# Token tile 2 of the expert sums: from PE and DVE to GpSimd and indirect DMA

### Which function is being tuned?

```python
_, idx = lax.top_k(masked, TOP_K)                    # 8 of 64 experts for each token
wts = jnp.take_along_axis(scores, idx, axis=1)
wts = wts / jnp.sum(wts, axis=-1, keepdims=True) * ROUTED_SCALE
...
hb = jax.nn.silu(xb @ w_gate[e]) * (xb @ w_up[e])    # D = 1024, FE = 256
return acc.at[toks].add((hb @ w_down[e]).astype(jnp.float32) * gates[:, None]), None
...
x = layer_norm(ALPHA * x + ffn, ln_g[layer, 1], ln_b[layer, 1])
```

### Which lines change?

For turns 0 to 27 of each layer PE and DVE sum tiles 0 and 1 alone (four fills in place of six). GpSimd adds `yh + yl` into `sent` and writes its rows with an indirect DMA to a DRAM buffer of 512 rows, one for each token of tile 2 and each of its 8 chosen experts; slots of other tokens get a row number out of bounds and are not written. The row numbers come from a table `dest`, which passes through the place matmul, and DVE writes them into `slot_at`. ScalarE waits for the addition before it overwrites `yh`, and DVE waits for the DMA before it overwrites `slot_at`. In turns 28 to 31 and the last sums PE does all three tiles. Meanwhile GpSimd reads the DRAM rows back, sums the eight of each token, and adds the sum to `x` ahead of the last sums. The buffer is zeroed at the start of each layer.

```diff
+PART_FILLS = 4
-SUM_BANKS = (7, 4, 5, 6, 7, 4)
-LAST_SUM_BANKS = (4, 5, 7, 6, 5, 7)
+SUM_BANKS = (7, 4, 5, 6)
+LAST_SUM_BANKS = (4, 5, 7, 6)
+SENT = PAIRS - QUAD
...
+        def pool_experts(gp, l):
...
+            gp.memset(sent[:, :], 0.0).then_inc(s["sent_made"], 1)
+            gp.wait_ge(s["sent_made"], 1)
+            for k in range(TAIL_SLOTS // P):
+                gp.dma_start(slots[k * P:(k + 1) * P, :], sent[:, :]).then_inc(s["slots_zeroed"], 16)
...
+            def send(r, turn, u):
+
+                i = r * PAIRS + turn
+                gp.wait_ge(s["y_ready"], 2 * i + 1)
+                gp.tensor_tensor(sent[:, :], yh[:, :].bitcast(F32), yl[:, :].bitcast(F32), ALU.add).then_inc(s["sent_made"], 1)
+                gp.wait_ge(s["sent_made"], r * SENT + turn + 2)
+                gp.sem_inc(s["y_summed"], 1)
+                gp.indirect_dma_start(out=slots, out_offset=bass.IndirectOffsetOnAxis(ap=slot_at[1 - u][:, 0:1], axis=0),
+                                      in_=sent[:, :], in_offset=None, bounds_check=TAIL_SLOTS - 1, oob_is_err=False)\
+                  .then_inc(s["tail_sent"], 16)
+                gp.wait_ge(s["tail_sent"], (r * SENT + turn) * 16 + 16)
+                gp.sem_inc(s["slot_free"], 1)
...
+            for c in range(2):
+                for r0, n in ((0, TAIL), (SAMPLE_ROW, N_DEC)):
+                    gp.dma_start(xg_own[64 * c + r0:64 * c + r0 + n, :].rearrange("p (k d) -> p k d", k=TOPK),
+                                 src[r0:r0 + n, :, c * 512:(c + 1) * 512]).then_inc(s["tail_in"], 16)
+            gp.wait_ge(s["tail_in"], 16 * 4)
+            for i, w in enumerate((2048, 1024, 512)):
+                gp.tensor_tensor(xg_own[:, 0:w], xg_own[:, 0:w], xg_own[:, w:2 * w], ALU.add).then_inc(s["tail_step"], 1)
+                gp.wait_ge(s["tail_step"], i + 1)
+            gp.dma_start(xg_own[0:64, 512:1024], xg_own[64:128, 0:512]).then_inc(s["tail_in"], 16)
+            gp.wait_ge(s["tail_in"], 16 * 5)
+            gp.wait_ge(s["added"], rounds * ROUND_ADDS + 1)
+            gp.tensor_tensor(x[0:64, 2, :], x[0:64, 2, :], xg_own[0:64, 0:1024], ALU.add).then_inc(s["tail_step"], 1)
...
-            def high_out(u, i, n):
+            def high_out(u, i, n, summed):
                 act.wait_ge(s["gate_ready"], 2 * i + 3)
+                act.wait_ge(s["y_summed"], summed)
...
                     dve.wait_ge(s["place_copied"], i + 2)
+                    dve.wait_ge(s["slot_free"], sent_before + 1)
                     for e in range(2):
-                        h, c0 = slice(64 * e, 64 * e + 64), P + 2 * (2 * q + e)
+                        h, c0 = slice(64 * e, 64 * e + 64), 2 * PLACED + 2 * q + e
+                        dve.tensor_scalar(slot_at[u][h, :], place_b[h, c0:c0 + 1], NOWHERE, None, ALU.add)
...
+            dve.wait_ge(s["tail_step"], 4)
```

More of the change, by code:

```diff
@@ L66 @@
 GROUP_E = 2 * QUAD
-PLACED = P + 2 * GROUP_E
+DEST_COLS = GROUP_E
+WT_COLS = 2 * GROUP_E
+PLACED = DEST_COLS + WT_COLS + P
+DIRECT = P + WT_COLS
+TAIL_SLOTS = 64 * TOPK
+NOWHERE = 2.0 * TAIL_SLOTS
 SLOTS = 64
@@ L74 @@
 FILLS = 2 * TILES
-SUM_BANKS = (7, 4, 5, 6, 7, 4)
-LAST_SUM_BANKS = (4, 5, 7, 6, 5, 7)
+PART_FILLS = 4
+SUM_BANKS = (7, 4, 5, 6)
+LAST_SUM_BANKS = (4, 5, 7, 6)
+SENT = PAIRS - QUAD
+ROUND_ADDS = PART_FILLS * SENT + FILLS * QUAD
 HALF_SUM_BANKS = (7, 2, 3, 6, 7, 2)
@@ L94 @@
 CST, CST_W = layout([("ident", 128), ("before", 128), ("ones", 128), ("iota", SLOTS), ("valid", TILES),
-                     ("thr", MAX_ROUNDS - 1), ("lower_group", NG * NG), ("two_idents", E)])
+                     ("thr", MAX_ROUNDS - 1), ("lower_group", NG * NG), ("two_idents", E), ("slot_base", 1)])
 MIX, MIX_W = layout([("gla", (LEVELS + 1) * 64), ("turn", 2 * T_COLS),
@@ L120, in constants @@
     put(cst, CST, "two_idents", np.tile(np.eye(E), (2, 1)))
+    put(cst, CST, "slot_base", TOPK * p - 1 - NOWHERE)
     mix = np.zeros((P, MIX_W), f)
@@ L280, in sums_of, with adds_before, places_tail @@
     return (LAST_SUM_BANKS if m == BODY - 1 else SUM_BANKS), False
+def adds_before(m, last):
+    return PART_FILLS * m + ((FILLS - PART_FILLS) * max(m - QUAD, 0) if last else 0)
+def places_tail(m, last):
+    return last and m >= QUAD - 1
 def fill(f, by_half):
@@ L379, in build @@
         kd = mb("kd", [P, TILES, 256])
+        wg2 = mb("wg2", [P, 256])
         w_lo = mb("w_in_lo", [P, 8 * 1024])
@@ L404, in build @@
         sq = mb("sq", [P, 512])
-        wg2 = mb("wg2", [P, 256])
         bg = mb("bg", [P, 2])
@@ L444, in eb @@
             return sb(name, shape, dt, moe_ctx)
-        w_rt = eb("w_rt", [P, 8, E])
+        sent = eb("sent", [P, D])
+        w_rt = sent[:, 0:8 * E].rearrange("p (k e) -> p k e", k=8)
         wslot = [eb(f"wslot{u}", [P, 12288]) for u in (1, 0)][::-1]
@@ L469, in build @@
         gslot = eb("gslot", [P, 2, 1])
+        dest = eb("dest", [P, E + GROUP_E], F32R)
+        slot_at = [eb(f"slot_at{u}", [P, 1], I32) for u in range(2)]
         sg = eb("sg", [P, FE])
@@ L475, in build @@
         pos_x = eb("pos_x", [P, TILES, E + GROUP_E])
-        wt_x = eb("wt_x", [P, TILES, E])
         w_split = eb("w_split", [P, TILES, E + GROUP_E, 2], F32R)
@@ L504, in build @@
         tmp = rb("tmp", [P, TILES, E])
+        wt_x = rb("wt_x", [P, TILES, E])
+        ranks = rb("ranks", [P, E])
         route_ctx.close()
@@ L572, in build @@
         L = [{n: sem(f"{n}_{l}") for n in (
-            "router_in", "shared_in", "pool_c_in", "pool_scaled", "gu_in0", "gu_in1", "down_in0", "down_in1", "pool_in", "x_split", "xl_ready", "w_ready",
-            "lg_exp", "sel_ready", "rounds_ready", "init",
+            "router_in", "shared_in", "gu_in0", "gu_in1", "down_in0", "down_in1", "x_split", "xl_ready", "w_ready",
+            "sel_ready", "rounds_ready", "init",
             "gu_done0", "gu_done1", "down_done0", "down_done1", "xg_done0", "xg_done1", "xg_copied0", "xg_copied1",
             "pick_ready", "sg_ready", "h_ready", "ht_done", "ht_copied", "place_done", "place_copied", "gate_ready",
-            "yh_ready0", "yh_ready1", "sum_done", "added", "y_half", "y_ready", "next_round")} for l in range(DEPTH)]
+            "yh_ready0", "yh_ready1", "sum_done", "added", "y_half", "y_ready", "next_round",
+            "y_summed", "tail_sent", "slot_free", "sent_made", "slots_zeroed", "tail_in", "tail_step")} for l in range(DEPTH)]
+        for n in ("pool_in", "pool_c_in", "pool_scaled"):
+            L[1][n] = sem(n)
         block = ctx.enter_context(nc.Block())
@@ L595, in load_shared @@
             s = L[l]
-            sp.dma_start(w_rt[:, :, :], a["moe_router_w"][l].rearrange("(p k) e -> p k e", k=8)).then_inc(s["router_in"], 16)
+            sp.dma_start(w_rt, a["moe_router_w"][l].rearrange("(p k) e -> p k e", k=8)).then_inc(s["router_in"], 16)
             for name, dst in (("gate", sh_gate), ("up", sh_up), ("down", sh_down)):
@@ L655, in sp_experts @@
                 sp.dma_start(pool_s, a["pool_scale"].partition_broadcast(P)).then_inc(n, 16)
+                sp.wait_ge(s["tail_step"], 1)
                 sp.wait_ge(s["down_done1"], uses)
@@ L707, in _ @@
             sp.wait_ge(stored, 16 * (MIX_STORES + 2))
+        def pool_experts(gp, l):
+            s = L[l]
+            slots = a["tail_slots"][l]
+            gp.wait_ge(s["rounds_ready"], 1)
+            rounds = gp.value_load(n_rounds[0:1, 0:1], min_val=1, max_val=MAX_ROUNDS)
+            banks.full(gp, ("lgT", l))
+            gp.wait_ge(s["init"], 5 - l)
+            gp.memset(sent[:, :], 0.0).then_inc(s["sent_made"], 1)
+            gp.wait_ge(s["sent_made"], 1)
+            for k in range(TAIL_SLOTS // P):
+                gp.dma_start(slots[k * P:(k + 1) * P, :], sent[:, :]).then_inc(s["slots_zeroed"], 16)
+            gp.wait_ge(s["slots_zeroed"], 16 * (TAIL_SLOTS // P))
+            gp.wait_ge(s["w_ready"], 2 - l)
+            def send(r, turn, u):
[9 more added lines that the diff above has]
+                gp.sem_inc(s["slot_free"], 1)
+            with gp.Fori(0, rounds) as r:
+                with gp.Fori(0, SENT // 2) as j:
+                    for u in range(2):
+                        send(r, 2 * j + u, u)
+            src = slots.rearrange("(t k) d -> t k d", k=TOPK)
+            for c in range(2):
[10 more added lines that the diff above has]
+            gp.tensor_tensor(x[0:64, 2, :], x[0:64, 2, :], xg_own[0:64, 0:1024], ALU.add).then_inc(s["tail_step"], 1)
@@ L775, in _ @@
                 if l:
-                    gp.dma_start(x[CACHE_ROW:CACHE_ROW + 15, 2, :], a["cache_pool"][0]).then_inc(s["pool_c_in"], 16)
                     gp.wait_ge(x_ready, 6)
@@ L792, in _ @@
                 load_ln(l, 1)
+                if l == 0:
+                    gp.dma_start(x[CACHE_ROW:CACHE_ROW + 15, 2, :], a["cache_pool"][0]).then_inc(L[1]["pool_c_in"], 16)
+                pool_experts(gp, l)
         ident = const("ident")
@@ L830, in gather, with place_add @@
```

(80 more changed lines are left out.)

### What did one profiled run look like?

How to read it: one execution, slowest core, us unless ns; L and a number is a source line. 1 busy time by engine, 2 the same in 40 slices (tenths; PEclk the granted TensorE clock), 3 DMA queues, 4 the chain that set the end, 5 groups by cost and what they waited for, 6 DMA issues and landing times.

```text
span 1386.7 us, 17816 instructions
## 1 busy us (share of the span) xinstructions
PE 1330.3 (96%) x6542; PEld 688.2 (50%) x6542; DVE 607.7 (44%) x1187; ACT 343.1 (25%) x689; POOL 46.0 (3%) x93
## 2 busy tenths in 40 slices
PE   6999989999999999999999789999999999999995
PEld 4566446544444445444444665444445544444442
DVE  0666466333333343433344774333434343343445
ACT  1643331222212222222221332222222222221213
POOL 6110110000000000000000100000000000000000
PEclk9999989999999999999999989999999999999998
DMA  9403228599989989998999625999899989998991
GB/s 280 118 7 123 88 87 306 233 388 388 388 358 395 385 342 421 394 387 344 420 394 397 228 91 187 367 386 391 341 411 385 387 360 411 389 387 358 395 397 52
DMA packets 72116, 435.71 MB, mean 314 GB/s; under 512 B 12915, under 2 KB 15075, under 8 KB 22016
## 3 DMA queue, kind: packets, MB, share of 16 engines
q1 hardware_dynamic: 69248, 428.13, 77.8%
q0 software_dynamic: 2816, 6.87, 1.6%
HBM read 433.23 MB, written 1.76 MB: 314 GB/s over the span
## 4 chain that ended last, share of the span: by engine, by line
PE 94%; DVE 3%; ACT 1%; issue 1%; DMA 1%; SPq 0%; DVEq 0%
PE bank L897 32%; PE bank L818 19%; PE bank L852 16%; PE bank L846 14%; PE bank L802 3%; PE bank L1236 3%; PE bank L907 1%; PE bank L985 1%; PE bank L1022 1%; DMA sb_x<-in_x_sample_dram 1%; PE bank L1013 0%; PE bank L1315 0%; ACT sb_xt L1419 0%; DVE sb_x L1723 0%; PE bank L1153 0%
## 5 line engine op out<-in xcount | busy, mean ns | idle before, releaser
L1638 DVE TENSOR_TENSOR sb_x<-sb_x,bank 128x512 f32<-128x512 f32 (+1 forms) x396 | 242.1, 680 | 103.2 <-PE bank L846 102.9
L852 PE MATMUL bank<-sb_wslot,sb_ht 128*64 128x512 f32 x1024 | 231.0, 593 | 0.0
L897 PE MATMUL bank<-sb_wslot,sb_xg_own 128*64 128x512 f32 x1024 | 226.5, 595 | 1.8 <-ACT sb_xg_own L1367 1.8
L897 PE MATMUL bank<-sb_wslot,sb_xt 128*64 128x512 f32 x1024 | 226.8, 595 | 0.0
L1661 DVE TENSOR_TENSOR sb_hh<-sb_sg,bank 128x256 f32<-128x256 f32 x64 | 27.0, 421 | 374.2 <-ACT sb_sg L1389 374.2
L1644 DVE SCALAR_TENSOR_TENSOR sb_yl<-bank,sb_gslot,sb_yh 128x512 fp32r<-128x512 f32 x128 | 96.1, 751 | 161.3 <-ACT sb_yh L1373 161.3
L1389 ACT ACTIVATE sb_sg<-bank 128x256 f32<-128x256 f32 x64 | 24.6, 384 | 552.3 <-PE bank L897 552.3
L846 PE MATMUL bank<-sb_yh,sb_place 128*128 128x512 f32 x396 | 159.4, 403 | 0.0
L846 PE MATMUL bank<-sb_yl,sb_place 128*128 128x512 f32 x396 | 156.5, 395 | 0.0
L852 PEld LDWEIGHTS bank<-sb_wslot,sb_ht 128*64 128x64 f32 x1024 | 72.8, 137 | 144.5 <-issue 140.6
L818 PE MATMUL bank<-sb_pick,sb_xh 128*128 128x512 f32 x384 | 142.9, 401 | 0.0
(11 more groups left out here) (311 smaller groups left out, 1034.9 us busy)
## 6 DMA issues: line engine op xcount, KB each, us to landing
sb_wslot<-in_moe_w_gate_dram SPq DMA_DIRECT2D x64, 2048.0 KB, 8.2
sb_wslot<-in_moe_w_up_dram SPq DMA_DIRECT2D x64, 2048.0 KB, 13.0
sb_wslot<-in_moe_w_down_dram SPq DMA_DIRECT2D x64, 2048.0 KB, 15.4
sb_w_in_hi<-in_w_in_dram SPq DMA_DIRECT2D x2, 2048.0 KB, 14.7
sb_w_in_lo<-in_w_out_dram SPq DMA_DIRECT2D x1, 4096.0 KB, 13.9
sb_w_in_lo<-in_w_in_dram SPq DMA_DIRECT2D x2, 1024.0 KB, 11.2
sb_ln_g<-in_ln_g_dram POOLq DMA_DIRECT2D x4, 512.0 KB, 4.6
sb_ln_b<-in_ln_b_dram POOLq DMA_DIRECT2D x4, 512.0 KB, 5.9
```

Of the source, the lines that this page charges most:

```text
L852: last = pe.matmul(y_b[c][64 * e:64 * e + 64, :], ht[:, k, 64 * e:64 * e + 64], w_down[u][:, e, k * D + c * 512:k * D + (c + 1) * 512], st ...
L897: last = pe.matmul(gu_b[64 * e:64 * e + 64, :], xgt[b][:, k, sl], w_gu[u][:, :, e, k * FE:(k + 1) * FE], start=k == 0, stop=k == DK_SLICES ...
L1638: dve.tensor_tensor(dst, dst, banks.tile[order[f]][0:rows, :], ALU.add).then_inc(s["added"], 1)
```

### What were the times without the change?

| | |
|---|---|
| three runs | 1389.86, 1390.92, 1391.96 us |
| the profiled execution's span | 1386.7 us |
| PE busy | 1330.3 us, 96% |
| DVE busy | 607.7 us, 44% |
| ScalarE busy | 343.1 us, 25% |
| GpSimd busy | 46.0 us, 3% |
| weight queue, share of the 16 DMA engines | 77.8% of the span, 428.13 MB |
| chain that ended last | PE 94%, DVE 3%, ACT 1%, DMA 1% |
| of it the sums, L846 | 14% |

### Faster or slower?

Run time went down by 2.5%.

The changed kernel takes 1355.68 us (median of four runs, 1352.42 to 1359.54) against 1390.39 us before: a ratio of 0.9752, 95% interval 0.9733 to 0.9772. The profiled execution spans 1355.5 us.

The account below looks back on a forecast made before the run. PE, never idle at full clock in the expert stage, was taken as the limit. Savings of 52 and perhaps 2 us, less some us for weights and perhaps 2 us per layer for the readback, gave 1340 us, between 1332 and 1356.

Parts of the forecast that it names:

- The saving: Expert stage, PE: four of twelve sum matmuls, 0.233 us each, leave 56 turns, gaining 52 us, plus perhaps 2 us.
- bank waits: Last turn of each body: later fills waited for DVE to free a bank; perhaps 2 us more saved over both layers.
- The weights: Expert turns of 15.4 us: weights need 408 GB/s where DMA has shown 420; tight but holds, some us allowed.
- the sends to DRAM: Rows written to DRAM in the expert turns: they add about one per cent to the weight stream.
- GpSimd's chain of addition, indirect DMA and release: Each turn, from yl written to DVE's next row numbers, some 16 us later: should fit with several us to spare.
- the third: Readback and additions in each layer's last four turns: little on the path, perhaps 2 us per layer at start and end.
- The slower case that was named: GpSimd's chain takes, say, 18 us, so all 56 turns wait: about 1486 us; chance of slower overall 0.08.

### Why was the prediction right in direction and short in size?

**The main cause.** The kernel went from 1390.4 to 1355.7 us. Taking four of the twelve sum matmuls out of 56 turns saves 55 us of PE's time, and 20 of them are given back to the change's own readback, GpSimd's loads that bring 1.5 MB of rows back from DRAM near the end of each layer. Without the readback the kernel takes 1335.4 us, with it 1355.7 us; without the indirect DMAs that write the rows, but with the readback, it takes 1355.1 us.

The forecast was 1340 us, between 1332 and 1356: a saving of 51 us, of which 35 came. The range held by 0.3 us, and that is luck, as no term of the sum stood for what the readback does to the weights.

**The saving was right.** Predicted: four matmuls of 0.233 us less in 56 turns, 52 us, and 2 us from bank waits. Measured: 28 turns take 455.1 us before and 427.4 us after, 27.7 us less in each layer, 55.4 in all. PE was never idle there (in the kernel before it was busy for 100 us of the 100 from 400 to 500 us, in the changed kernel as well), so all of it was gained.

**The weights were tight and held, as said, but for the readback.** The prediction counted the sends to DRAM against the weight stream, about one per cent, and allowed some us. In the 28 turns PE waited for no weight, with the DMA engines near 420 GB/s for most of them. That the sends matter little was right: leaving them out moved the kernel from 1355.7 to 1355.1 us.

**GpSimd's chain of addition, indirect DMA and release fits in the turn, as said, with less to spare.** It takes 2.4 us for the addition, 0.9 us to the issue, 1.0 us for it, and 8.1 us more until the indirect DMA has landed: 12.3 us of a turn of 15.4. At the end of a loop body two writes of `yl` are only 8.5 us apart (489.88 and 498.42 us in the trace), and there the addition had to wait for the DMA before it, 6 times of 56. PE felt none of it: 28 turns take 427.4 us with the indirect DMAs and without.

**The step that failed is the third: "the readback and its additions have four turns ... I expect little of it on the path".** It asked when the readback's result is wanted, and there it was right: the last addition to `x` ended at 750.2 us, and DVE's last sums began at 751.1. It did not ask what the readback does to the queue that loads the weights. The 1.5 MB came in beside weights that already used the engines fully. In layer 0 the up weights of pair 30 landed 27.3 us after issue, where those of the pair before took 16.1, and PE wanted them after 21.7. PE stood for 5.7 us, and its granted clock fell, to a mean of 0.72 over the next ten: the next 32 matmuls took 9.97 us in place of 7.09. That is 8.6 us; in layer 1 it was 6.4 and 2.4, 8.8 us. The term was sized at about 2 us per layer, with starts and ends in it; it measured 20.3 us over both layers by the medians. In the profiles 17.5 of them lie in the last turns, 1.0 between the layers, and 2.2 before the experts start, where executions differ anyway.

**What the slower clock adds.** The matmuls of the gate and up products last 592 ns in the median, at a granted clock of 1.00, which is 2.4 GHz, and the longest behind the wait 1112 ns, near double, as at the lower level of 1.2 GHz. With half the readback PE waits 1.1 us at most for these weights and none of these matmuls is above 644 ns. The Trainium skill, "TensorE: Matmul & The Clock Gate", Part 1, tells of two states of the array's clock, a throttled one at half rate and a full one; the 592 and 1112 ns in this trace agree.

**The slower case that was named did not occur.** A chain of 18 us on GpSimd would have held every turn; it took about 12.

Not tried: the same sums with the rows read back earlier, in small parts over the turns, or as whole 4 KB rows. Whether the bytes of the readback, its short pieces of 2 KB or the 16 and 32 partitions that each part lands in make it so dear stays open.

### What carries over to other kernels?

Where the DMA engines already run near their highest rate in the trace, here 420 GB/s at a share of 1.0, a load on another queue can be paid for by the load that is wanted next, however late its own result is needed: set it against the spare time of the other queue in that very stretch, not against the average of the span. Spare time at one load also covers the delay of the loads queued behind it, so a load that seems to fit can still cost time later: half of the readback kept the wait for expert weights to 1.1 us at most and yet cost 9.3 us by the medians, where the whole cost 20.3. And a wait of PE can cost more than its length, as when the clock fell behind it and 5.7 us became 8.6.

### What did the hardware show that was not expected?

Two streams together moved much less than one. DMA view of the changed kernel in two stretches of 4 us, 688 to 692 us, before most of the readback's packets, and 696 to 700, within it (queue: packets, MB, share of 16 engines):

```profile
DMA packets 229, 1.68 MB, mean 420 GB/s; under 512 B 16, under 2 KB 16, under 8 KB 32
...
q1 hardware_dynamic: 213, 1.61, 101.0%
q0 software_dynamic: 16, 0.07, 4.0%
...
DMA packets 183, 1.07 MB, mean 268 GB/s; under 512 B 8, under 2 KB 8, under 8 KB 98
...
q1 hardware_dynamic: 91, 0.68, 65.1%
q0 software_dynamic: 90, 0.37, 33.8%
```

The weight queue (q1) does not only get two thirds of the engines; its packets, 7.5 KB as before, also take longer: 16 engines x 4 us x 1.01 / 213 = 0.30 us each alone, and 16 x 4 x 0.651 / 91 = 0.46 us beside the readback. So 1.57 MB of readback, which would be 3.7 us at 420 GB/s, delayed the weights by 11 us (27.3 in place of 16.1). Why the packets take longer, no run here shows. The Trainium skill, "DMA: Bandwidth & Descriptors", section "Issuing engines are not separate DMA queues", says that DMAs started from scalar, sync or gpsimd run on the same 16 engines and interleave. The shares agree: they add up to the whole.

The indirect DMA, of which most rows are out of bounds, is cheap for the engines: 56 sends took (13024 - 4960) / 56 = 144 packets and (17.13 - 14.48) / 56 = 0.047 MB each, by the queue's line with and without them. That fits the rows that are in bounds: 48 tokens x 8 experts / 32 pairs = 12 rows of 4 KB, 0.049 MB. The HBM line of the profile's page counts all rows of each send: 35.31 MB written with the sends and 5.95 without, a difference of 56 x 128 rows x 4 KB. Here it is no measure of what the DMA moved.
